# A limit of two transfers in flight for the loads of w_gate and w_up in a fused hybrid decoder layer on eight cores

**Trace summary.** The page is one execution under the profiler, slowest core; times in us unless marked ns, Lnnn a source line. Parts: engine busy times, 40 slices in busy tenths (PEclk is TensorE's granted clock), DMA queues, the critical chain, the costliest instruction groups (busy, mean ns, idle before and its releaser), DMA issues.

```text
span 168.3 us, 2338 instructions; the slowest of 8 cores (166.5 to 168.3 us)
## 1 busy us (share of the span) xinstructions
PE 153.1 (91%) x914; PEld 90.6 (54%) x914; DVE 56.9 (34%) x118; ACT 52.4 (31%) x85; POOL 37.5 (22%) x61
## 2 busy tenths in 40 slices
PE   7999999999999999998999999999968999674790
PEld 2568888888887235787654333333313464432440
DVE  3754677556832655987122000000001200000011
ACT  3475447644672605695303000000001410400021
POOL 4563576447303893001110100000000000000000
PEclk9999999999999999999999999999996999999996
DMA  5999999999999999999999999999999999999802
GB/s 135 242 307 336 327 346 312 348 340 302 277 328 353 346 332 324 327 347 340 352 332 353 345 341 331 343 356 348 335 354 325 329 341 345 335 325 235 313 18 62
DMA packets 10871, 52.11 MB, mean 310 GB/s; under 512 B 1213, under 2 KB 1770, under 8 KB 7660
## 3 DMA queue, kind: packets, MB, share of 16 engines
q1 hardware_dynamic: 10656, 51.80, 93.4%
q10 hardware_dynamic: 204, 0.17, 0.3%
HBM read 51.70 MB, written 0.26 MB: 309 GB/s over the span
## 4 chain that ended last, share of the span: by engine, by line
PE 69%; DMA 21%; SPq 4%; ACT 3%; issue 1%; DVE 0%; DVEq 0%; ACTq 0%
PE ps L1057 20%; DMA land<-in_w_down 18%; PE ps L814 10%; PE ps L816 9%; PE ps L815 9%; PE ps L902 4%; PE ps L1009 4%; DMA land<-in_w_in 3%; SPq L355 2%; SPq L356 2%; PE ps L993 1%; PE ps L934 1%; PE ps L852 1%; PE ps L1119 1%; PE ps L967 1%
## 5 line engine op out<-in xcount | busy, mean ns | idle before, releaser
L1057 PE MATMUL ps<-land,h 128*64 128x512 f32 (+1 forms) x192 | 40.4, 578 | 2.1 <-DMA land<-in_w_up 2.1
L1057 PEld LDWEIGHTS ps<-land,h 128*64 128x64 f32 x192 | 14.2, 141 | 26.7 <-issue 26.6
L1119 PE MATMUL ps<-land,bias 128*64 128x256 f32 x176 | 21.3, 385 | 6.5 <-DMA land<-in_w_down 6.4
L1119 PEld LDWEIGHTS ps<-land,bias 128*64 128x64 f32 x176 | 11.9, 136 | 15.4 <-DMA land<-in_w_down 9.4
L793 DVE SCALAR_TENSOR_TENSOR v<-ps,small,kT 128x512 f32<-128x512 f32 (+1 forms) x3 | 2.1, 706 | 38.9 <-PE ps L1057 38.9
L579 ACT ACTIVATE kT<-ps,small 128x512 f32<-128x512 f32 (+1 forms) x3 | 2.0, 652 | 41.0 <-PE ps L1057 41.0
L429 POOL CAST hz<-h 128x128 fp32r<-128x128 f32 x16 | 11.1, 720 | 14.6 <-DVE h L624 14.6
L814 PE MATMUL ps<-w_hi,h 128*128 128x512 f32 x32 | 12.6, 393 | 0.0
L816 PE MATMUL ps<-w_hi,h 128*128 128x512 f32 x32 | 12.5, 390 | 0.0
L815 PE MATMUL ps<-w_lo,h 128*128 128x512 f32 x32 | 12.5, 389 | 0.0
L814 PE MATMUL ps<-h,w_hi 128*128 128x512 f32 x28 | 10.9, 389 | 0.0
(11 more groups left out here) (171 smaller groups left out, 214.7 us busy)
## 6 DMA issues: line engine op xcount, KB each, us to landing
land<-in_w_gate SPq DMA_DIRECT2D x8, 1408.0 KB, 22.5
land<-in_w_up SPq DMA_DIRECT2D x8, 1408.0 KB, 25.5
land<-in_w_down SPq DMA_DIRECT2D x9, 1024.0 KB, 34.4
land<-in_w_in SPq DMA_DIRECT2D x6, 1024.0 KB, 16.4
land<-in_w_out SPq DMA_DIRECT2D x8, 512.0 KB, 18.2
land<-in_w_in SPq DMA_DIRECT2D x7, 512.0 KB, 15.5
land<-in_xT SPq DMA_DIRECT2D x8, 256.0 KB, 12.0
land<-in_w_down SPq DMA_DIRECT2D x3, 512.0 KB, 32.1
```

Source lines behind the costliest of these rows:

```text
L1057: last = pe.matmul(ps[s * OWN:(s + 1) * OWN, bank + j, 0:n], h2[:, k % 4, k // 4, :], raw(kind, k)[:, s * HALF_FF + c0:s * HALF_FF + c0 + ...
L1119: last = pe.matmul(ps[n * OWN:(n + 1) * OWN, OUT_BANK[q], 0:c1 - c0], actT[:, f, s * OWN:(s + 1) * OWN], raw("d", c)[:, at + c0:at + c1], ...
```

**Starting point.**

| what | before |
|---|---|
| time, median of 2 runs | 169.55 us (169.13 to 169.97) |
| time of the profiled execution | 170.04 us |
| its span on the slowest core, core 6 | 168.3 us (cores: 166.5 to 168.3) |
| TensorE busy | 153.1 us (91%) |
| HBM read | 51.70 MB, 309 GB/s over the span |
| queue of the loads (q1), share of 16 DMA engines | 93.4% |
| chain that ended last, by engine | PE 69%, DMA 21%, SPq 4%, ACT 3% |
| its largest parts | PE L1057 20%, DMA w_down 18% |
| mean granted TensorE clock, core 6 | 0.981 |

**Reference program.**

```python
h = rms_norm(x, norm_mix[l])
proj = h @ w_in[l]                                  # 1024 -> 2560
q, k, v, u, z = jnp.split(proj, [...], axis=-1)
y_b = moba_attention(q.reshape(shp), k.reshape(shp), v.reshape(shp), rel_bias)
y_a = chunked_gmlp(u, z, gmlp_ln_g[l], gmlp_ln_b[l], w_spatial[l], b_spatial[l])
y = jnp.concatenate([rms_norm(y_b, out_norm_b[l]), rms_norm(y_a, out_norm_a[l])], axis=-1)
x = x + y @ w_out[l]
h = rms_norm(x, norm_ffn[l])
# D_FF = 2816
x = x + (jax.nn.silu(h @ w_gate[l]) * (h @ w_up[l])) @ w_down[l]
return rms_norm(x, norm_final)
```

**Change tried.** Before it issues a `g` or `up` block other than those of row blocks 0 and 4 (the first two in the order of use), and before the first tile of w_down, SyncE also waits until the transfer two places ahead in `LOADS` has landed in full. That covers 12 blocks and one tile of w_down: for `g` 1 it waits for `g` 4, for `up` 1 for `up` 4, and so on, and for `d` 0 it waits for `g` 7. The other tiles of w_down are issued as before.

```diff
@@ -339,6 +339,8 @@
                 if kind == "uz" and i >= JOINED:
 
                     continue
+                if kind in ("g", "up") and i not in K_ORDER[:2] or (kind, i) == ("d", 0):
+                    wait_landed(sp, *LOADS[r - 2][:2])
                 place, src = raw(kind, i), source(kind, i)
                 if kind == "q" or (kind, i) == ("d", FT - 1):
                     place = place.rearrange("p (k n) -> p k n", k=2)
```

**Outcome.** New time over old: 1.0129, so slower.

The changed kernel takes 171.99 us (median of 11 runs, 170.56 to 173.57) against 169.78 us before (10 runs, 168.74 to 170.65): ratio 1.0129, 95% interval 1.0092 to 1.0166. It is 2.2 us slower. The two executions whose traces are compared here differ by less, 1.3 us (170.04 and 171.37 us). In the one after the span of the slowest core, core 1, is 169.6 us, that of the other cores 167.3 us and more.

The account below looks back on a forecast made before the run. The prediction took the kernel to be bound by its transfer rate from the gate and up blocks to the last w_down tile. It added 0.3 us for idling to 169.55 us: about 169.9 us, range 168.3 to 172.8 us.

Parts of the forecast that it names:

- the path to the end is the stream of transfers: Gate and up blocks to last w_down tile: transfer rate sets the end, DMA engines fully busy at 347 GB/s.
- The start time of 2.2 us: At each wait, a newly issued block needs 2.2 us from issue to landing, counted from a 4 KB transfer.
- about 2 us are to spare in each of the 13 places: At each wait, 4.2 us of work behind the landing covers the 2.2 us start; slowest engine loses 0 us.
- about 1 us in 10: Drift between the DMA engines, read from share 0.90 in the stream's last stretch.
- What I allowed 0.3 us for: Brief idling of engines ahead of the slowest by more than 2 us: 0.3 us in all.
- Engines that run ahead will idle briefly, but those don't set the end.: At the waits, engines ahead of the slowest by more than 2 us idle briefly without setting the end.
- The tiles of w_down are free of the wait and fill the queue again.: After the first w_down tile, the others have no wait and refill the queue within a few us.
- The strongest way to the other side: Engines alternate as slowest, skew exceeds spare 2 us; 0.3 us lost per wait, about 173.5 us; slower by over 2%: 0.15.

**Why the prediction was right in kind and too low.**

**Main cause.** The time went from 169.78 to 171.99 us because each new wait hands the next block over late for the DMA engines that are ahead. SyncE issues when the slowest of 16 engines has finished the block two ahead. The fastest is then well into the 4.2 us block behind it: at the issue it had 2.4 us of work left on average, while a start takes 2.1 us. A block took 4.39 us of stream after, against 4.23 us before, which over 12 blocks is 1.8 us; it took 4.53 us where 1.8 us were left and 4.30 us where 2.9 us were. Idle time is 0.5 us of this; in the rest packets took longer, the first of a block above all, and why a late issue makes them longer is not shown. With the distance lengthened from two to three transfers, and all 13 waits kept, the kernel took 0.998 (0.993 to 1.003) of the time before: the cost was gone.

**What bounds the stage.** The prediction said that the path to the end is the stream of transfers. Right: the rate from 80 to 125 us fell from 341 to 327 GB/s, which is 1.9 us of stream, and the last up block landed 1.3 us later, the ninth w_down tile after the first 1.0 us later, as means of the cores. The two executions traced differ by 1.3 us; the medians by 2.2 us.

**The start time of 2.2 us**, taken from a 4 KB transfer. Right: with one transfer in flight, each of 12 waits put the last up block back by 2.1 us.

**The step that failed: "about 2 us are to spare in each of the 13 places", with 0 us lost each.** It took 4.2 us less 2.2 us and left out that the 16 engines don't stand level when the wait ends. I read "about 1 us in 10" of drift from the busy share of 0.90 in the stream's last 10 us, but the landing records show 2.9 us between the first and the last engine in the kernel before. With that spread the engine ahead would have 1.3 us left, less than a start. With the waits the spread was 1.9 us, and it had 2.4 us left: 0.3 us to spare on average instead of 2 us, and none in a quarter of the hand-overs. Nor was a start the whole price: only 6% of all engines had less than 2.1 us left, while the first packets took 619 instead of 520 ns as a mean of all. What I allowed 0.3 us for measured 2.2 us, about 0.17 us for each of 13 waits.

**"Engines that run ahead will idle briefly, but those don't set the end."** Partly wrong. Over the 12 blocks the first landing lost some 2 us, but the last one lost 1.2 us too. The engines' roles are not marked in the trace; that the last engine isn't always the same would explain it, but this is argued, not shown. Only part of the loss is idle time: at a late hand-over the idle time rose from 3 to 43 ns on average and the first packet's duration from 520 to 619 ns, together about 1.3 us; some 0.6 us more lie in the packets inside a block (530 ns instead of 522). With three ahead, where the cost was gone, they took 532 ns as well, so the cause of this part stays open.

**"The tiles of w_down are free of the wait and fill the queue again."** They do: nine are issued in 5.1 us. But the one wait ahead of them costs 0.5 us alone (mean span of the cores 170.3 against 169.7 us), and the 12 waits of gate and up alone 1.8 us (168.5 against 166.8 us). The cost may not be shared evenly: a single late hand-over took the engines' spread from 2.6 to 1.7 us.

**The strongest way to the other side** that the prediction named (the skew of the engines exceeds the spare time, 0.3 us lost at each wait, 173.5 us) was nearest to what came about, at a little over half of its price: the skew used up the spare time, though the engines idled for less than 0.1 us each time.

**The rival that fell.** Two blocks in the queues might be slower in themselves. With every block cut in halves of its columns, at most two blocks' bytes in the queues, but each half issued as soon as its counterpart two blocks ahead had landed, the mean span of the cores was 171.4 us; with the same halves and no waits it was 171.5 us. So few bytes in flight cost nothing. That few transfers cost something in themselves is not excluded by this pair, which has four halves in flight. Against it speaks that the cost of a hand-over in the changed kernel followed the time left, while a fixed cost of two transfers would be the same at each. An issue on the first engine's finish in place of the last one's, the direct test, was not tried.

**What to carry to other kernels.**

A limit on transfers in flight costs nothing as long as the bytes behind the one waited for last longer than the start of a transfer plus the spread of the engines. Here that is an estimate of 2.1 + 2.9 = 5.0 us or 1.7 MB; what the runs bound it by is that one block of 4.2 us was too little, and three halves of 6.3 us or two blocks of 8.4 us were enough. Take the spread from the landing records of one transfer, not from the busy share, which stayed at 0.97 to 1.00 while the rate fell by 4%. If a limit is needed, choose it by the bytes that stay behind the transfer waited for. If transfers must be cut, cut them by columns (1% here) rather than by partitions (23%).

**What the runs showed of the hardware.**

- A DMA engine's next block costs twice when it comes late: with one transfer in flight the engine idled 2.2 us on average and its first packet of 11,264 bytes took 875 ns, against 506 ns as the mean of all packets of that stretch.
- In transfers over 64 partitions a packet of 11,264 bytes took 812 ns, over 128 partitions 522 ns, and the stream ran at 223 instead of 341 GB/s, though the two halves were queued right behind each other. The engines counted as busy throughout. The Trainium skill, "SBUF — State Buffer", section "Can I just issue two DMAs to hit both halves?", says that this doesn't fuse; the run agrees.
- Rows of 5,632 bytes instead of 11,264, in twice as many transfers, cost 1%: 171.5 us against 169.6 us by mean span, without any wait.
- The 16 engines of a core finish one transfer some 2.9 us apart (2.6 to 3.4 us, means of the cores) and keep that distance over 80 us of stream, in the kernel before. One late hand-over squeezes it from 2.6 to 1.7 us, and over the 25 us that follow it stays near 2.1 us.
